# Three float32r products for each weight product, or one plain float32 product: a decoder step on one Trainium2 core

## The chip, the cores and the metric

The kernel runs on one core of one Trainium2 chip. The metric is the device time of one execution in microseconds (us), the median of timed runs. The engines are TensorE (PE in the profile; PEld are its weight loads), VectorE (DVE), ScalarE (ACT), GpSimd (POOL) and SyncE (SP), whose queue issues the transfers from memory.

## What is computed

One layer of a hybrid decoder for a prompt of 512 tokens and for 8 sequences of 8 new tokens, 576 tokens in all, width 1024, everything in float32. Cut to what matters here:

```python
def swiglu(h, w_in, w_out):                       # w_in 1024 x 5632, w_out 2816 x 1024
    g, u = jnp.split(h @ w_in, 2, axis=-1)
    return (jax.nn.silu(g) * u) @ w_out

def decoder_layer(x, c, mixer, ln_g, ln_b, w_ada, b_ada, f1_in, f1_out, f2_in, f2_out, w_o):
    mod = (jax.nn.silu(c) @ w_ada + b_ada).reshape(c.shape[0], N_ADA, 1, D_MODEL)
    sh1, sc1, g1, sh2, sc2, g2, sh3, sc3, g3 = [mod[:, i] for i in range(N_ADA)]
    h = x * (1.0 + sc1) + sh1
    x = layer_norm(DEEPNORM_ALPHA * x + FFN_RES * g1 * swiglu(h, f1_in, f1_out), ln_g[0], ln_b[0])
    h = x * (1.0 + sc2) + sh2
    mixed, state = mixer(h)                       # h @ w_qkv (1024 x 3072), rotary, two attentions
    x = layer_norm(DEEPNORM_ALPHA * x + g2 * (mixed @ w_o), ln_g[1], ln_b[1])
    h = x * (1.0 + sc3) + sh3
    x = layer_norm(DEEPNORM_ALPHA * x + FFN_RES * g3 * swiglu(h, f2_in, f2_out), ln_g[2], ln_b[2])
    return x, state
```

The mixers are a dilated window attention (8 heads of 64) and a differential attention (4 heads of 128), over the prompt and, for the 8 sequences, over 2048 cached positions each. Keys and values of the new tokens are outputs as well.

## The kernel before

Activations lie with the width on the partitions: `xT` holds 8 blocks of 128 x 576. Each weight product works on chunks of a weight matrix (128 rows by 1024 or 1408 values per partition) that SyncE loads into the two slots of `w32`.

**High and low parts.** Each weight product is made of three float32r products. ScalarE copies a loaded chunk into `whi` with type float32r (`split_hi`, line 257). VectorE subtracts that from the chunk and has the low part `wlo` (`split_lo`, line 263). The activations are split in the same way, into `hhi` and `hlo` for the modulated input (`modulate_scalar`, lines 361 to 378, `modulate_vector`, lines 349 and 354) and into `ffhi` and `fflo` for the gate's output (lines 648 and 670). TensorE then adds up whi by xhi, whi by xlo and wlo by xhi in PSUM:

```python
for n, (w, x) in enumerate(((wh, xhi), (wh, xlo), (wl, xhi))):
    for h in range(2):
        m = pe.matmul(ps[:, banks + h, 0:TH], w, x[:, kk, h * TH:(h + 1) * TH],
                      start=(kk == 0 and n == 0), stop=(kk == kall - 1 and n == 2))
```

TH is 288, half of the 576 tokens (line 290, `chunk_products`; line 272, `block_products`, for the first pair of chunks, where block after block of the input is taken as it gets ready).

**Stages, in order.** (1) Start: tokens are turned, the first modulation vectors are made from `w_ada` (`ada_products`, line 714). (2) Feed-forward 1 in: 44 chunks of 8 blocks, a gate chunk and an up chunk per step of 128 inner columns. ScalarE takes the silu of the gate sum from PSUM (line 641), VectorE multiplies with the up sum (line 663). The first seven steps also hold the rest of the ada products, two groups each. (3) Feed-forward 1 out: 16 chunks of 11 blocks, two for each of 8 output blocks d. VectorE adds the result to `xT` (lines 507 to 518), and TensorE sums mean and variance (lines 416 to 438). (4) The norm, then modulation 2: `normalise` (line 327), `centre` (line 314). (5) Head sums (`qkv_tensor`, line 932): six groups g of 512 columns, four chunks each. The activations are the loaded operand here and the weights run through, 512 columns a product, for five token tiles (four of 128, one of 64). Groups 0, 1, 3 and 4 (`ROTS`) are queries and keys: VectorE rotates their sums out of PSUM (`rotate`, lines 979 to 991), TensorE turns them (`turn_rot`, line 898), ScalarE copies them to `QT` or `KT` (line 949). Groups 2 and 5 are values, copied by ScalarE (line 953). The sums use six banks of PSUM in turn, the turned tiles two. (6) Attention, an order written out by hand over 8 sequences of 8 quarters. (7) `mix_*`: the norm of the sample heads (lines 1557 to 1589) and the split of the attention output `QT`. (8) The mixers' projection with `w_o`: 8 chunks of 8 blocks. (9) Norm, modulation 3, feed-forward 2 in and out, norm, and the output turned back.

**What sets the order.** Each engine runs its own list of instructions and waits on semaphores. A chunk goes through `w_..._landed`, `w_..._hi`, `w_..._lo` and `w_..._used`: the load of a chunk waits until its predecessor in the slot has been split, the split until the predecessor has been used, TensorE for the low part. VectorE and ScalarE therefore have splits between their other work, at places fixed in the code.

## Time and profile before

| | |
|---|---|
| median of 3 timed runs | 1707.53 us (1699.67 to 1707.74) |
| the profiled execution | 1696.01 us |
| its span, first to last instruction | 1694.2 us |
| mean granted TensorE clock | 0.963 |
| TensorE busy | 1521.1 us (90%) |
| TensorE weight loads busy | 1332.2 us (79%) |
| VectorE busy | 666.9 us (39%) |
| ScalarE busy | 510.0 us (30%) |
| GpSimd busy | 65.7 us (4%) |
| the chain that ended last, by engine | TensorE 77%, DMA 6%, VectorE 5%, ScalarE 3% |
| moved by DMA | 245.71 MB, 145 GB/s in the mean |

The busy times are sums over the whole span, and matmuls are pipelined: a matmul's record is longer than the step from its start to the next one's. A row of the timeline merges neighbouring records of one line and form ("x8"). Idle time is told beside what ended it, and a granted clock of 1.00 is 2.4 GHz and 0.50 is 1.2 GHz.

### The profile page before, as it was taken

How to read it: one execution, taken by the hardware profiler on the slowest of the kernel's cores; microseconds unless marked ns; L12 is line 12 of the kernel's file. 1: busy time of each engine (PE TensorE's matmuls, PEld its weight loads, DVE VectorE, ACT ScalarE, POOL GpSimd, SP SyncE). 2: the span in 40 equal slices, each digit the busy share in tenths (PEclk: the TensorE clock that was granted, in tenths of full speed). 3: DMA queues.
4: the chain of work that ended last, by engine and by line, in shares of the span. 5: the costliest groups of instructions: out<-in, count | busy, mean ns of one | idle time of the engine just before them, and what ended most of it. 6: DMA issues, size and time to landing. Idle time of an engine off the chain costs nothing.

```text
span 1694.2 us, 31954 instructions
## 1 busy us (share of the span) xinstructions
PE 1521.1 (90%) x12575; PEld 1332.2 (79%) x12575; DVE 666.9 (39%) x1333; ACT 510.0 (30%) x835; POOL 65.7 (4%) x162
## 2 busy tenths in 40 slices
PE   4899999989998999878888878877899999989996
PEld 2788999989996767655655555546799999989995
DVE  0322323322435523345555545645642322322334
ACT  2422222221123222234444344443342222221122
POOL 0100000000002000000000000000010000000000
PEclk8899999989998999989999999987989999999998
DMA  9994222223222232378899998863212222223211
GB/s 335 388 317 128 75 87 80 81 81 86 77 70 77 66 118 75 101 217 264 265 279 265 260 274 253 269 209 101 75 50 87 75 86 84 76 71 101 82 57 57
DMA packets 212323, 245.71 MB, mean 145 GB/s; under 512 B 8512, under 2 KB 152378, under 8 KB 209155
## 3 DMA queue, kind: packets, MB, share of 16 engines
q1 hardware_dynamic: 212226, 244.42, 47.1%
q8 instruction: 61, 1.00, 0.2%
q14 instruction: 36, 0.29, 0.1%
HBM read 237.31 MB, written 7.08 MB: 144 GB/s over the span
## 4 chain that ended last, share of the span: by engine, by line
PE 77%; DMA 6%; DVE 5%; SPq 4%; issue 4%; ACT 3%; ACTq 0%; DVEq 0%
PE ps L290 52%; PE ps L932 10%; DMA kv<-in_cache_diff_k_dram 3%; PE ps L1274 2%; DMA wada<-in_w_ada_dram 2%; PE ps L1221 2%; SPq L1138 2%; PE ps L1233 2%; PE ps L714 2%; PE ps L1317 2%; PE ps L272 2%; SPq L1118 2%; DVE PP L1450 1%; DVE KC L1442 1%; PE ps L1292 1%
## 5 line engine op out<-in xcount | busy, mean ns | idle before, releaser
L257 ACT ACTIVATE whi<-w 128x1024 fp32r<-128x1024 f32 (+1 forms) x152 | 170.9, 1128 | 777.6 <-PE ps L290 663.6
L263 DVE TENSOR_TENSOR wlo<-w,whi 128x1024 fp32r<-128x1024 f32 (+1 forms) x152 | 199.8, 1317 | 413.4 <-ACT whi L257 412.9
L290 PE MATMUL ps<-hhi,whi 128*128 128x288 f32 x1472 | 317.9, 298 | 9.1 <-DVE wlo L263 5.4
L290 PE MATMUL ps<-hhi,wlo 128*128 128x288 f32 x1472 | 316.3, 297 | 0.0
L290 PE MATMUL ps<-hlo,whi 128*128 128x288 f32 x1472 | 316.1, 296 | 0.0
L290 PEld LDWEIGHTS ps<-hhi,whi 128*128 128x128 f32 x1472 | 238.0, 190 | 15.3 <-DVE wlo L263 6.2
L290 PEld LDWEIGHTS ps<-hlo,whi 128*128 128x128 f32 x1472 | 238.1, 189 | 0.0
L290 PEld LDWEIGHTS ps<-hhi,wlo 128*128 128x128 f32 x1472 | 238.1, 189 | 0.0
L290 PE MATMUL ps<-ffhi,whi 128*128 128x288 f32 x704 | 152.5, 299 | 12.3 <-DVE wlo L263 12.3
L1221 PEld LDWEIGHTS ps<-ident,kv 128*128 128x128 f32 (+1 forms) x896 | 97.5, 145 | 74.4 <-issue 58.0
L290 PE MATMUL ps<-fflo,whi 128*128 128x288 f32 x704 | 151.7, 297 | 0.0
L290 PE MATMUL ps<-ffhi,wlo 128*128 128x288 f32 x704 | 151.7, 297 | 0.0
L1221 PE MATMUL ps<-ident,kv 128*128 128x128 f32 (+1 forms) x896 | 120.7, 275 | 31.9 <-DMA kv<-in_cache_diff_k_dram 16.0
L290 PEld LDWEIGHTS ps<-ffhi,whi 128*128 128x128 f32 x704 | 114.7, 191 | 13.1 <-issue 13.1
L290 PEld LDWEIGHTS ps<-fflo,whi 128*128 128x128 f32 x704 | 114.8, 191 | 0.0
L290 PEld LDWEIGHTS ps<-ffhi,wlo 128*128 128x128 f32 x704 | 114.6, 191 | 0.0
L663 DVE TENSOR_TENSOR tmp<-tmp,ps 128x576 f32<-128x576 f32 x44 | 33.2, 755 | 202.7 <-PE ps L290 201.2
L1442 DVE COPY KC<-ps 128x512 f32<-128x512 f32 (+2 forms) x128 | 75.4, 589 | 95.1 <-PE ps L1221 66.0
L1274 PE MATMUL ps<-kv,PTd 128*32 128x128 f32 (+1 forms) x1792 | 67.3, 282 | 49.8 <-ACT PTd L1396 31.8
L1368 ACT ACTIVATE KC<-ps 128x512 f32<-128x512 f32 (+2 forms) x128 | 65.2, 509 | 141.0 <-PE ps L1221 141.0
L932 PE MATMUL ps<-whi,hhi 128*128 128x512 f32 (+1 forms) x240 | 96.7, 403 | 8.4 <-ACT hlo L361 5.5
L1274 PEld LDWEIGHTS ps<-kv,PTd 128*32 128x32 f32 (+1 forms) x1792 | 45.5, 111 | 67.3 <-ACT PTd L1396 32.1
(197 smaller groups left out, 1695.3 us busy)
## 6 DMA issues: line engine op xcount, KB each, us to landing
w<-in_ffn_w_in_dram SPq DMA_DIRECT2D x88, 512.0 KB, 3.8
wada<-in_w_ada_dram SPq DMA_DIRECT2D x18, 2048.0 KB, 13.2
kv<-in_cache_diff_k_dram SPq DMA_DIRECT2D x128, 256.0 KB, 4.8
kv<-in_cache_diff_v_dram SPq DMA_DIRECT2D x128, 256.0 KB, 3.6
w<-in_ffn_w_out_dram SPq DMA_DIRECT2D x32, 704.0 KB, 4.7
w<-in_w_qkv_dram SPq DMA_DIRECT2D x24, 512.0 KB, 3.6
kv<-in_cache_win_k_dram SPq DMA_DIRECT2D x16, 768.0 KB, 6.1
kv<-in_cache_win_v_dram SPq DMA_DIRECT2D x16, 768.0 KB, 8.8
```

Of the source, the lines that this page charges most:

```text
L257: nc.scalar.activation(whi[:, slot, 0:w], w32[:, slot, 0:w], ACT.Copy).then_inc(ph.hi, 1)
L263: nc.vector.tensor_tensor(wlo[:, slot, 0:w], w32[:, slot, 0:w], whi[:, slot, 0:w].bitcast(F32), ALU.subtract).then_inc(ph.lo, 1)
L272: m = nc.tensor.matmul(ps[:, banks + h, 0:TH], w, x[:, kk, h * TH:(h + 1) * TH], start=(kk == 0 and n == 0), stop=(kk == kall - 1 and n == 2))
L290: m = pe.matmul(ps[:, banks + h, 0:TH], w, x[:, kk, h * TH:(h + 1) * TH], start=(kk == 0 and n == 0), stop=(kk == kall - 1 and n == 2))
L714: m = pe.matmul(ps[32 * j:32 * j + 32, 4 + i % 2, 0:256], cT[:, k, :], wada[n % 4][:, k % 4, j * 256:(j + 1) * 256], start=(k == 0), stop= ...
L932: m = pe.matmul(ps[0:n, qkv_bank(g, t), :], x[:, kk, t * P:t * P + n], w, start=(kk == 0 and n3 == 0), stop=(kk == DB - 1 and n3 == 2))
L1118: page = [eng.value_load(pages[0:1, ds(b * NPAGE + tile + k, 1)], min_val=0, max_val=diff_k.shape[1] - 1) for k in range(n)]
L1138: eng.dma_start(slot[:, k, :], src).then_inc(s, 16)
L1221: mm = pe.transpose(ps[:, f % 2, k * kw:(k + 1) * kw], kv(c % 2)[0:kw, k, f * P:(f + 1) * P], ident[0:kw, 0:kw])
L1274: mm = pe.matmul(ps[32 * f:32 * f + 32, 4, 0:P], PTd[0:kw, tile, 32 * f:32 * f + 32], kv(2 + c % 2)[0:kw, k, f * P:(f + 1) * P], start=(ti ...
L1368: eng.activation(KC[:, f, 0:w], ps[:, 0, 0:w], ACT.Copy).then_inc(sem("d_kca"), 1)
L1442: eng.tensor_copy(KC[:, f, 0:w], ps[:, 1, 0:w]).then_inc(sem("d_kcv"), 1)
```

## The change

All weight products are made in plain float32, one product in place of three, straight from the loaded chunk. `w32`, `whi` and `wlo` with two slots each give way to one tile `wt` of four slots, and the splits on ScalarE and VectorE are gone, for the weights and for the activations (`h`, `ff` and `QT` are used as they are). One count of used chunks, `w_used`, runs through the whole kernel, and the load of a chunk waits for the use of the one four before it.

```diff
-        w32, o = place("w32", [P, 2, WCH])
-        whi, o = place("whi", [P, 2, WCH], F32R)
-        wlo, treg = place("wlo", [P, 2, WCH], F32R)
+        wt, wend = place("wt", [P, SLOTS, WCH])
...
         def load_chunk(ph, c, slot, src, nk):
+            if not isinstance(c, int) or ph.base + c >= SLOTS:
+                nc.sync.wait_ge(sem("w_used"), ph.base + c - (SLOTS - 1))
+            dst = wt[:, slot, 0:ph.width].rearrange("p (k n) -> p k n", k=nk)
+            nc.sync.dma_start(dst, src).then_inc(sem(f"w_landed{slot}"), 16)
...
+        def block_products(slot, k, x, kk, kall, banks, hf):
+            return nc.tensor.matmul(ps[:, banks + hf, 0:TH], wt[:, slot, k * P:(k + 1) * P], x[:, kk, hf * TH:(hf + 1) * TH],
+                                    start=(kk == 0), stop=(kk == kall - 1))
...
         def modulate_vector(st):
             if st > 0:
                 normalise(st - 1, 0)
                 normalise_samples(st - 1)
+                for d in range(1, DB):
+                    if d >= CENTRED:
+                        centre(st - 1, d)
+                    normalise(st - 1, d)
```

Before the output projections of the feed-forwards TensorE no longer waits for the last split. It waits for the last but one product of gate and up, and for the last one only at the last block of the second chunk:

```diff
+                    if n_half == 2 and d == 0 and hh == 1:
+                        hooks[nk_chunk - 1] = lambda: pe.wait_ge(sem("ffn_mul"), (st // 2 + 1) * FB)
+                    if n_half == 2 and d == 0 and hh == 0:
+                        pe.wait_ge(sem("ffn_mul"), (st // 2 + 1) * FB - 1)
+                        pe.wait_ge(sem("ffn_silu"), (st // 2 + 1) * FB)
```

In the first pair of chunks the second half of the tokens (with the samples, whose input now comes straight from GpSimd) follows four blocks behind the first (`LATE = 4`), not two.

In the head sums ScalarE copies every sum out of PSUM, queries and keys into a new tile `raw`, and VectorE rotates from `raw`. The bank is free with the copy. The turns on TensorE stand behind the chunks by the table `TURNS` instead of three and two behind the second and third:

```diff
+        TURNS = ((0, 1), (2,), (3, 4), ())
...
-                                for x, w, n3 in ((hhi, wh, 0), (hlo, wh, 1), (hhi, wl, 2)):
-                                    m = pe.matmul(ps[0:n, qkv_bank(g, t), :], x[:, kk, t * P:t * P + n], w,
-                                                  start=(kk == 0 and n3 == 0), stop=(kk == DB - 1 and n3 == 2))
+                                m = pe.matmul(ps[0:n, qkv_bank(g, t), :], h[:, kk, t * P:t * P + n], wt[:, c, k * QW:(k + 1) * QW],
+                                              start=(kk == 0), stop=(kk == DB - 1))
...
+            def copy_out(g, t):
                 n = tokens(t)
                 tile_summed(eng, g, t)
+                if g in VS:
+                    eng.activation(V[0:n, VS.index(g), t, :], ps[0:n, qkv_bank(g, t), :], ACT.Copy).then_inc(sem("vout"), 1)
+                else:
+                    r = ROTS.index(g) * (PT_ + 1) + t
+                    if r >= PT_ + 1:
+                        eng.wait_ge(sem("raw_read"), r - PT_)
+                    eng.activation(raw[0:n, t, :], ps[0:n, qkv_bank(g, t), :], ACT.Copy).then_inc(sem("raw_out"), 1)
             for g in range(6):
+                for t in range(PT_ + 1):
+                    copy_out(g, t)
+                if g in ROTS:
                     for t in range(PT_ + 1):
+                        copy_turned(g, t)
```

GpSimd waits for the last rotation (`raw_read`, 20) before it clears `QP` for the attention. At the mixers' projection `mix_pair` takes the place of `mix_tensor` and of the first two output blocks:

```diff
+            pe.wait_ge(sem("d_out"), 4 * NB)
+            pe.wait_ge(sem("p_out"), HEADS)
+            for half in range(2):
+                for d in range(2):
+                    if half == 0:
+                        wait_chunk(pe, wo, d, d)
+                    for k in range(4 * half, 4 * half + 4):
+                        for hf in range(2):
+                            m = block_products(d, k, QT, k, DB, 2 * d, hf)
+                    if half == 0 and d == 0:
+                        pe.wait_ge(sem("m_sq"), 1)
+                        pe.matmul(ps[:, 5, 0:4 * NSM], one_v[:], tmp[:, 0, 0:4 * NSM], start=True, stop=True).then_inc(sem("m_mean"), 1)
+                    if half == 1:
+                        m.then_inc(sem("w_used"), 1)
+                if half == 0:
+                    pe.wait_ge(sem("m_rms"), 1)
+                    pe.wait_ge(sem("r_rms"), 4)
```

The order on TensorE there, before (`On` is the last turned sample output, `one_v` the mean of the squares, `hhi` and `hlo` the parts of the attention output):

```order
L1329 MATMUL ps<-ident,On 128x128 [waits d_on]
L1557 MATMUL ps<-tmp,one_v 128x256 [waits m_sq]
L290 MATMUL ps<-hhi,whi 128x288 [waits m_hlo,w_o_lo]
L290 MATMUL ps<-hhi,whi 128x288
L290 MATMUL ps<-hlo,whi 128x288 x2
L290 MATMUL ps<-hhi,wlo 128x288 x2
L290 MATMUL ps<-hhi,whi 128x288 [waits m_hlo]
```

And with the change:

```order
L1229 MATMUL ps<-ident,On 128x128 [waits d_on]
L254 MATMUL ps<-QT,wt 128x288 [waits w_landed0,p_out,d_out]
L254 MATMUL ps<-QT,wt 128x288 x7
L1468 MATMUL ps<-tmp,one_v 128x256 [waits m_sq]
L254 MATMUL ps<-QT,wt 128x288 [waits w_landed1]
L254 MATMUL ps<-QT,wt 128x288 x7
L254 MATMUL ps<-QT,wt 128x288 [waits r_rms,m_rms]
L254 MATMUL ps<-QT,wt 128x288 x15
```

Sixteen products of window heads moved ahead of the wait for the norm of the others, and the mean of squares stands between them.

The order on ScalarE from modulation 2 into the head sums, with the change (the first group's sums, its turned tiles, then the second group):

```order
L326 ACTIVATE h<-xT,modT 128x512 [waits step_nrm,fused]
L326 ACTIVATE h<-xT,modT 128x512 [waits step_nrm] x7
L874 ACTIVATE raw<-ps 128x512 [waits qkv_sum] x4
L874 ACTIVATE raw<-ps 64x512 [waits w_used]
L864 ACTIVATE QT<-ps 128x4x128 [waits qk_turned] x4
L864 ACTIVATE QT<-ps 128x4x64 [waits qk_turned]
L874 ACTIVATE raw<-ps 128x512 [waits raw_read,qkv_sum] x4
L874 ACTIVATE raw<-ps 64x512 [waits raw_read,w_used]
```

The copies of queries and keys from PSUM are new on this engine, and the 24 splits that stood between the turned tiles are gone.

## Rows read from the trace of the kernel before

**Rows 1.** The page: the chain that ended last, shares of the span by line.

```profile
PE ps L290 52%; PE ps L932 10%; DMA kv<-in_cache_diff_k_dram 3%; PE ps L1274 2%; DMA wada<-in_w_ada_dram 2%; PE ps L1221 2%; SPq L1138 2%; PE ps L1233 2%; PE ps L714 2%; PE ps L1317 2%; PE ps L272 2%; SPq L1118 2%; DVE PP L1450 1%; DVE KC L1442 1%; PE ps L1292 1%
```

**Rows 2.** Stretches: length, busy PE, PEld, DVE, ACT, POOL, granted clock, DMA share, GB/s.

```profile
363.60:368.30 4.70, 0.03 (x1) 0.06 (x1) 2.56 (x3) 4.04 (x5) 0.00 (x0) 0.55 0.00 0
...
514.80:528.60 13.80, 6.32 (x51) 3.87 (x50) 11.32 (x19) 6.22 (x9) 2.49 (x2) 0.73 0.40 135
528.60:714.40 185.80, 179.15 (x800) 138.44 (x800) 77.29 (x118) 46.32 (x64) 7.76 (x10) 0.97 0.24 80
714.40:1152.90 438.50, 346.81 (x4064) 236.67 (x4064) 228.89 (x734) 189.56 (x433) 31.70 (x110) 0.96 0.86 254
1152.90:1160.10 7.20, 1.24 (x3) 0.52 (x3) 7.13 (x10) 6.24 (x11) 0.00 (x0) 0.50 0.00 0
...
1217.50:1231.90 14.40, 8.24 (x54) 5.59 (x46) 12.16 (x20) 6.80 (x12) 2.49 (x2) 0.73 0.13 38
...
1519.50:1524.10 4.60, 0.00 (x0) 0.01 (x1) 2.51 (x3) 4.06 (x5) 0.00 (x0) 0.68 0.00 0
...
1668.00:1694.20 26.20, 12.69 (x90) 9.83 (x80) 16.50 (x29) 10.43 (x16) 0.00 (x0) 0.74 0.26 90
```

**Rows 3.** The chain in order of time: start, length, what.

```profile
53.20 12.68 PE ps L272 x93
...
75.90 1.86 PE ps L714 x32
...
582.76 20.74 PE ps L932 x90
...
1248.98 269.06 PE ps L290 x2016
```

**Rows 4.** Groups by line, the first of the three products of each kind.

```profile
L290 PE MATMUL ps<-hhi,whi 128*128 128x288 f32 x1472 | 317.9, 298 | 9.1 <-DVE wlo L263 5.4
...
L290 PE MATMUL ps<-ffhi,whi 128*128 128x288 f32 x704 | 152.5, 299 | 12.3 <-DVE wlo L263 12.3
...
L932 PE MATMUL ps<-whi,hhi 128*128 128x512 f32 (+1 forms) x240 | 96.7, 403 | 8.4 <-ACT hlo L361 5.5
```

**Rows 5.** TensorE's timeline, plain float32 products: starts of lines 416, 1317 and followers.

```profile
450.20 1.02 PE L416 MATMUL ps<-tmp,one_h 128*128 128x512 f32 x2
451.06 0.33 PE L417 MATMUL ps<-tmp,one_h 128*128 128x64 f32 x2
...
1086.86 2.42 PE L1317 MATMUL ps<-PTp,VH 128*128 128x512 f32 x8
1089.12 0.60 PE L1221 MATMUL ps<-ident,kv 128*128 128x128 f32 x4
...
1088.47 0.70 PE L1317 MATMUL ps<-PTp,VH 128*128 128x256 f32 x3
```

**Rows 6.** Timeline of the second norm, to the first head-sum product.

```profile
525.13 0.81 ACT L372 ACTIVATE hhi<-xT,modT 128x512 fp32r<-128x512 f32 x1 [0.32 <-DVE xT L327]
...
528.66 0.77 PE L932 MATMUL ps<-whi,hhi 128*128 128x512 f32 x1 [5.49 <-ACT hlo L361]
```

**Rows 7.** Three short stretches for the granted clock, columns as in rows 2.

```profile
528.60:534.70 6.10, 6.04 (x14) 4.79 (x15) 6.03 (x10) 4.39 (x7) 0.00 (x0) 0.50 0.01 3
...
1228.50:1237.80 9.30, 9.05 (x35) 8.40 (x36) 9.16 (x15) 6.90 (x11) 0.09 (x1) 0.50 0.00 0
745.00:765.00 20.00, 18.23 (x188) 12.02 (x187) 10.84 (x32) 8.79 (x21) 1.28 (x5) 1.00 1.02 268
```

**Rows 8.** Starts of two rotations on VectorE in the head sums.

```profile
585.40 0.68 DVE L979 TENSOR_TENSOR rab<-ps,ropet 128x512 f32<-128x512 f32 x1
...
587.64 0.69 DVE L979 TENSOR_TENSOR rab<-ps,ropet 128x512 f32<-128x512 f32 x1
```

**Rows 9.** Timeline from the last sample head to the mixers' projection.

```profile
1152.72 0.19 DVE L1507 TENSOR_TENSOR QT<-part,ps 128x32 f32<-128x32 f32 x1
...
1160.08 0.85 PE L290 MATMUL ps<-hhi,whi 128*128 128x288 f32 x2 [5.45 <-DVE wlo L263]
```

More of the change, by code:

```diff
@@ L14 @@
 F32 = mybir.dt.float32
-F32R = mybir.dt.float32r
 I32 = mybir.dt.int32
@@ L51 @@
 WCH = HB * P
+SLOTS = 4
 DENSE = 512
@@ L227, in build @@
         class Weights:
-            def __init__(self, name, chunks, width, before, run=0):
-                self.chunks, self.width, self.before, self.base = chunks, width, before, run * chunks
-                self.landed = [sem(f"{name}_landed{slot}") for slot in range(2)]
-                self.hi, self.lo, self.used = sem(name + "_hi"), sem(name + "_lo"), sem(name + "_used")
-        in1 = Weights("w_in", 2 * FB, DB * P, None)
-        out1 = Weights("w_out", 2 * DB, HB * P, in1)
-        qkv = Weights("w_qkv", 24, 2 * QW, out1)
@@ L236, in build @@
-        wo = Weights("w_o", DB, DB * P, qkv)
-        in3 = Weights("w_in", 2 * FB, DB * P, wo, run=1)
-        out3 = Weights("w_out", 2 * DB, HB * P, in3, run=1)
-        def load_chunk(ph, c, slot, src, nk):
-            if not (isinstance(c, int) and c < 2):
-                nc.sync.wait_ge(ph.lo, ph.base + c - 1)
-            elif ph.before:
-                nc.sync.wait_ge(ph.before.lo, ph.before.base + ph.before.chunks - 1 + c)
-            dst = w32[:, slot, 0:ph.width].rearrange("p (k n) -> p k n", k=nk)
-            nc.sync.dma_start(dst, src).then_inc(ph.landed[slot], 16)
@@ L248, in split_hi @@
-        def split_hi(ph, c, slot):
-            n = c // 2 * 16 if isinstance(c, int) else (c - slot) * 8
-            nc.scalar.wait_ge(ph.landed[slot], 8 * ph.base + n + 16)
-            if not (isinstance(c, int) and c < 2):
-                nc.scalar.wait_ge(ph.used, ph.base + c - 1)
-            elif ph.before:
-                nc.scalar.wait_ge(ph.before.used, ph.before.base + ph.before.chunks - 1 + c)
-            w = ph.width
-            nc.scalar.activation(whi[:, slot, 0:w], w32[:, slot, 0:w], ACT.Copy).then_inc(ph.hi, 1)
@@ L284, in chunk_products @@
-                if halves:
-                    pe.wait_ge(sem(halves[0]), halves[1] + kk + 1)
-                wh = whi[:, slot, k * P:(k + 1) * P]
-                wl = wlo[:, slot, k * P:(k + 1) * P]
-                for n, (w, x) in enumerate(((wh, xhi), (wh, xlo), (wl, xhi))):
-                    for h in range(2):
-                        m = pe.matmul(ps[:, banks + h, 0:TH], w, x[:, kk, h * TH:(h + 1) * TH],
-                                      start=(kk == 0 and n == 0), stop=(kk == kall - 1 and n == 2))
@@ L440, in project_tensor @@
             for d in range(DB):
+                if n_half == 1 and d < 2:
+                    if d == 0:
+                        mix_pair()
+                    continue
                 if d >= 2:
@@ L565, in project_scalar @@
             eng.activation(stat[:, 60:61], stat[:, 5:6], ACT.Sqrt)
-            for c in range(0 if n_half == 2 else 2, n):
-                split_hi(ph, c, c % 2)
-                if n_half == 2 and c >= 11:
-                    for d in {11: (0, 1), 12: (2, 3), 13: (4,), 14: (), 15: (5,)}[c]:
-                        square(d)
-                if n_half == 1 and c == 7:
-                    for d in range(5):
-                        square(d)
-            if after:
-                split_hi(after, 0, 0)
-            for d in (6,) if n_half == 2 else (5, 6):
+            for d in range(DB):
                 square(d)
-            if after:
-                split_hi(after, 1, 1)
-            square(DB - 1)
             eng.wait_ge(sem("step_mq"), st + 1)
@@ L634, in body @@
             def body(j, par):
-                last = isinstance(j, int) and j == FB - 1
-                if not last:
-                    split_hi(ph, 2 * j + 2, 0)
-                eng.wait_ge(ph.used, ph.base + 2 * j + 1)
+                eng.wait_ge(sem("w_used"), ph.base + 2 * j + 1)
                 if not (isinstance(j, int) and j < 2):
@@ L666, in body @@
                     ada_vector(MODS_AHEAD + j - 1)
-                if not last:
-                    split_lo(ph, 2 * j + 3, 1)
-                eng.wait_ge(sem("ffn_ffhi"), ffn * FB + j + 1)
-                eng.tensor_tensor(fflo[:, ds(j, 1), :].rearrange("p a t -> p (a t)"), tmp[:, 2 + par, :],
-                                  ffhi[:, ds(j, 1), :].rearrange("p a t -> p (a t)").bitcast(F32),
-                                  ALU.subtract).then_inc(sem("ffn_fflo"), 1)
-            pairs(eng, FB, body, tail=1, head=ADA_PAIRS if ffn == 0 else 1)
+            pairs(eng, FB, body, head=ADA_PAIRS if ffn == 0 else 1)
         def ffn_loads(ffn, ph_in, ph_out, w_in, w_out):
```

301 lines of the change are left out of this document (103 added, 198 removed).

## Prediction

> **What bounds the kernel now.** I read the page's busy times and its chain first. TensorE is busy for 1521 of 1694 us, and the chain that ended last lies on it for 77%: 52% in the weight products of line 290 and 10% in those of line 932 [rows 1]. VectorE and ScalarE are busy for 39% and 30% and hold 5% and 3% of the chain. So what the change does to TensorE's own time counts first, and relief of the two others counts only where TensorE stands waiting for them.
>
> The stretches show where that is [rows 2]. Outside the attention (714.4 to 1152.9) and the start, TensorE is idle for 4.7 and 4.6 us before the output projections of the feed-forwards, for 7.5 and 6.2 at the norms, 6.6 in the head sums, 6.0 before the mixers' projection and 13.5 at the end: 49 us. Hardly more can come back there from any relief of the other engines. The attention has idle time too, but the change puts no instruction into it and takes none out.
>
> The chain in order of time gives the pace of the products [rows 3]. 2016 of them, of 288 columns each, take 269.06 us: 0.1335 each. 90 of 512 columns take 20.74 with the last one's tail, 0.23 each, and I take 0.2275 without it. The groups [rows 4] give the counts: 1472 + 704 blocks and halves in line 290, each with three products, and 64 more in line 272 (two first pairs of 32). That is 3 x 2240 = 6720 products of 288 columns and 3 x 240 = 720 of 512. At these paces they cost 897 + 164 = 1061 us.
>
> **What one float32 product costs.** The change makes one plain float32 product of every three: 2240 of 288 columns and 240 of 512. The trace has such products on the full array, outside the weight work [rows 5]. Each instruction shows as two records. Line 416 has 512 columns; it starts at 450.20 and its follower at 451.06: 0.86 us, or 1.68 ns a column. The last two products of line 1317, 256 and 128 columns, start at 1088.47 and the follower at 1089.12: 0.65 us, 1.69 ns a column. The three float32r products cost 3 x 0.1335 / 288 = 1.39 ns a column. The weight loads do not show as a cost of their own there. For 288 columns I take 1.685 ns a column, 0.485 us, between those two. The bounds are 0.480 below, just under the cheaper row, and 0.508 above, from line 1317 as a whole: 1086.86 to 1089.12 is 2.26 us for 1280 columns, 1.77 ns each. For 512 columns I take 0.86. The new product time is 2240 x 0.485 + 240 x 0.86 = 1086 + 206 = 1293 us, 232 more than before.
>
> Those rows exclude a cheap float32 product in the stretches that they cover. The Trainium skill ("Perfetto Trace Analysis", section Engine Utilization, footnote 1) gives the array's rate as "÷2 for FP32_LOW_HIGH", half and not a quarter. By it the 2480 products would take about 646 us instead of 1293, and the kernel would get faster. The rows contradict it for this form, and the sum goes by the rows.
>
> **The change, stage by stage** (us; lengths from [rows 2] and, for the starts at 53.20 and 1248.98, from [rows 3]).
> - Up to 53.2: the same transfers and products. 0.
> - 53.2 to 368.3, feed-forward 1 in: 315.1 now. The first pair has 32 products, 15.5, the other 42 chunks 672, 325.9. What stays is 14 groups of ada products at 1.86 [rows 3] and the first silu, 27.4 together. The stop of 4.7 before the output projection goes: no split stands there any more, the weights lie ready in their slots, and the last block of `ff` is needed only 21 blocks on, some 20 us later. 368.8. **+53.7.**
> - 368.3 to 514.8, out: 146.5 now, of which about 3 is lost by half clock behind the stop. 352 x 0.485 + 2.6 for the statistics = 173.3. **+26.8.**
> - 514.8 to 528.6, norm: the first head-sum product waits for the second low part and starts at 528.66 [rows 6]. Now it needs only what is today the second high part, started by ScalarE at 525.13 and ended at 525.94. **-2.7.**
> - 528.6 to 714.4, head sums: 185.8 now. 240 x 0.86 = 206.4, 80 transposes at 0.11 = 8.7, and 3 for the half clock at its start, which stays [rows 7]. The 12 us that are over today are waits for splits and copies, and I cost what remains of them at nothing. The cover: a chunk lasts 10 x 0.86 = 8.6 us and its load is issued three chunks ahead. A tile's copy by ScalarE (0.6 us) and its rotation (2.24 us from 585.40 to 587.64, [rows 8]) come to 14 us for five tiles, in a group of 36. ScalarE has a new order there, five sums out and then five turned tiles, and VectorE waits for the copy; if that cover fails, see the second rival. 218.1. **+32.3.**
> - 714.4 to 1152.9, attention: 0. GpSimd's new wait for the last rotation ends a group (36 us) before its work starts, and the loads of masks and keys wait for what they did.
> - 1152.9 to 1217.5, mixers' projection: 64.6 now. The last sample head is written at 1152.72 to 1152.91, the first product starts at 1160.08 [rows 9]. Afterwards 16 products of the window heads (7.8 us) start at once, and the square, mean, root, reciprocal and scale of the others run under them. That chain is late next: today it takes until about 1159, and the products end at 1160.7, so no stop. 128 x 0.485 = 62.1, plus 3 of half clock, plus 2.6. 67.7. **+3.1.**
> - 1217.5 to 1249.0, norm and first pair: TensorE starts some 2 us earlier, after one normalise and one scale. But the first float32 products run at half clock, which lasts for 9.3 us here [rows 7], at 0.97 each. VectorE's pace falls to centre and normalise (1.4 a block) and is no longer above TensorE's. I get 33.3 for 31.5. **+1.8.**
> - 1249.0 to 1524.1, feed-forward 2 in with its stop of 4.6: 275.1 now; 325.9. **+50.8.**
> - 1524.1 to 1668.0, out: 143.9 now; 173.3. **+29.4.**
> - The end: 0. All other splits and subtractions lay beside TensorE's work and give nothing more.
>
> The sum is +195.2: 232 of product time less 37, some 27 of it idle time and the rest in the half-clock stretches behind the stops that go. The profiled execution took 1696.0 (span 1694.2), so 1891.2. The median of the three timed runs, 1707.5, is 0.7% above the profiled one, and the lowest 0.2%. I take 0.3% above: **1896 us**, some 11% slower. 0.5% (about 8 us) is what a measurement of this kernel can tell from no change.
>
> **The rivals.**
> 1. *Faster: a float32 product costs two records at the pace of one float32r product each.* It decides below 0.41 us for 288 columns: 1293 less the 195 of the sum, over 2667 products' worth of 288 columns. At 2 x 0.1335 and 2 x 0.23 the products take 598 + 110 = 708, 585 fewer, and the kernel 1306. For it: each is two records, not three or four. Against: both starts in [rows 5]. 2 in 100. (The footnote named above comes out on this side.)
> 2. *The new hand-over in the head sums stops TensorE.* The sums leave PSUM through ScalarE, which also copies turned tiles in a fixed order, and those wait for VectorE. If TensorE stood for a copy and a rotation at each of 20 rotated tiles, that is 20 x 2.84 = 57: 1953. Against: 14 us of such work in a group of 36. 5 in 100.
> 3. *Half clock through the product stages.* Behind quiet spots the granted clock is 0.50 for 6 to 9 us [rows 7]. If sparser products kept it there, the 1293 us would double: 3190. Against: 745 to 765 us holds plain float32 work with gaps, at clock 1.00 [rows 7]. 2 in 100. A later recovery alone, 6 us at each of five places, would cost 15 and lies in the range.
> 4. *The cost lies at its upper bound,* 0.508: +52, 1948. For it: line 1317 as a whole. Against: that figure holds the late start of its first record. 6 in 100.
>
> My forecast has 85 in 100.
>
> **How the numbers follow.** The low end, 1872: 0.480 a product gives -11, a third of the idle time that I leave in place some -7, and the timed median may lie with the profiled run (-5). The high end, 1935: two thirds of the way to 0.508 (+35), or half of rival 2, and a few us of spread. Rivals 1 and 3 lie outside, 2 and 4 mostly, about 15 in 100. Faster by over 0.5% is rival 1: 0.02. Within 0.5% would need a product at 0.41 just so: 0.01. Slower: 0.97.
>
> **What would show it.** Right: some 4480 records of 128x288 in place of 6720, 0.242 us from start to start; feed-forward 2 in lasting about 326 us at clock 1.00; no stop before the output projections; TensorE above 77% of the chain; head sums near 218 us; attention still 438. Wrong: a pair of records under 0.41 or over 0.51 us, a clock under 1.00 inside a feed-forward, waits of TensorE for ScalarE in the head sums over 10 us, or an attention stage that moved by more than 5.

## The result: 11% slower

| | before | with the change |
|---|---|---|
| median of 4 timed runs | 1707.63 us (1699.67 to 1709.42) | 1903.38 us (1893.88 to 1904.57) |
| ratio, 95% interval | | 1.1144 [1.1094, 1.1195] |
| profiled execution, span | 1696.01, 1694.2 | 1902.25, 1900.5 |
| mean granted TensorE clock | 0.963 | 0.977 |

The page after the change: busy times, the chain by engine and by line, and three groups of products (busy us, mean ns of one, then the idle time before them and what ended it).

```profile
PE 1753.1 (92%) x10095; PEld 1234.5 (65%) x10095; DVE 414.9 (22%) x1102; ACT 309.8 (16%) x624; POOL 61.1 (3%) x162
...
PE 81%; DMA 8%; SPq 4%; DVE 3%; issue 3%; ACT 1%; ACTq 0%; DVEq 0%
PE ps L254 58%; PE ps L847 11%; DMA kv<-in_cache_diff_k_dram 3%; SPq L1037 2%; PE ps L1121 2%; DMA wada<-in_w_ada_dram 2%; PE ps L1174 2%; SPq L1017 2%; PE ps L631 2%; DMA kv<-in_cache_win_k_dram 1%; PE ps L1217 1%; PE ps L1133 1%; PE ps L1192 1%; DVE PP L1350 1%; ACT PTd L1296 1%
...
L254 PE MATMUL ps<-h,wt 128*128 128x288 f32 x2816 | 689.8, 408 | 2.2 <-ACT h L326 1.9
...
L254 PE MATMUL ps<-ff,wt 128*128 128x288 f32 x1408 | 342.7, 406 | 0.0
...
L847 PE MATMUL ps<-wt,h 128*128 128x512 f32 (+1 forms) x480 | 216.6, 603 | 3.1 <-ACT h L326 3.1
```

The splits are gone: VectorE's busy share fell from 39% to 22% and ScalarE's from 30% to 16%. That bought little beside what the products cost, because the chain that ended last hardly lay on these two engines. It lay on TensorE for 77% and now does for 81%. The weight products, lines 290 and 932 in [rows 1], are lines 254 and 847 here, and went from 62% of the span to 69%. The 2816 + 1408 + 256 records of 288 columns and the 480 of line 847 are the two records of each of 2240 + 240 products.

The stretches of the changed kernel, divided where the prediction's terms are divided (some of them taken together); columns as in [rows 2]:

```profile
53.00:421.10 368.10, 368.10 (x1811) 279.96 (x1808) 18.22 (x35) 18.39 (x31) 2.16 (x7) 1.00 0.40 128
421.10:605.30 184.20, 179.10 (x807) 138.48 (x805) 27.67 (x62) 7.47 (x13) 1.34 (x2) 0.99 0.24 70
605.30:830.70 225.40, 225.33 (x560) 90.90 (x560) 47.05 (x90) 32.16 (x56) 7.55 (x10) 0.99 0.22 67
830.70:1279.40 448.70, 350.56 (x4064) 239.96 (x4064) 229.17 (x734) 190.44 (x433) 31.88 (x110) 0.95 0.86 249
1279.40:1347.00 67.60, 67.52 (x326) 52.18 (x326) 24.91 (x55) 5.32 (x10) 0.00 (x0) 0.98 0.23 64
1347.00:1374.40 27.40, 23.16 (x107) 16.27 (x99) 12.75 (x22) 9.72 (x13) 8.64 (x10) 0.88 0.07 20
1374.40:1700.40 326.00, 326.00 (x1344) 255.44 (x1345) 15.83 (x21) 15.16 (x23) 0.00 (x0) 1.00 0.24 71
1700.40:1900.50 200.10, 186.84 (x847) 145.75 (x845) 36.74 (x76) 14.78 (x23) 0.00 (x0) 0.97 0.20 59
1275.60:1282.40 6.80, 5.33 (x39) 3.75 (x40) 4.76 (x8) 0.42 (x1) 0.00 (x0) 0.50 0.92 249
1354.10:1360.90 6.80, 5.00 (x11) 3.60 (x12) 6.70 (x12) 4.23 (x6) 2.17 (x2) 0.50 0.00 0
```

TensorE has no idle time left in the two feed-forward-in stages (368.10 of 368.10 and 326.00 of 326.00). Their granted clock is 1.00, so nothing but TensorE's own products sets their length. What the product costs is seen in one row of its timeline inside feed-forward 2, over 138 records of line 254 (durations, then the first and the last start):

```profile
L254 PE MATMUL ps<-h,wt x414: 406/406/406, 1399.7 to 1499.9; 128*128 128x288 f32 x138
```

413 steps take 100.2 us: 0.2426 a record, 0.485 a product. (The row puts the records in three forms of 138 each; one form is shown.) Three float32r products cost 0.400.

The stops went where the change says. First the new stage border, from `h` to `ff` in feed-forward 2, then the samples' last head and the mixers' projection (start, length; in brackets the idle time before and its releaser):

```profile
1698.70 1.86 PE L254 MATMUL ps<-h,wt 128*128 128x288 f32 x7
1700.40 1.86 PE L254 MATMUL ps<-ff,wt 128*128 128x288 f32 x7
1700.80 0.75 DVE L586 TENSOR_TENSOR ff<-tmp,ps 128x576 f32 x1 [14.77 <-PE ps L254]
...
1279.24 0.19 DVE L1407 TENSOR_TENSOR QT<-part,ps 128x32 f32<-128x32 f32 x1
1279.48 5.56 PE L254 MATMUL ps<-QT,wt 128*128 128x288 f32 x16 [0.56 <-DVE QT L1407]
1284.88 0.59 PE L1468 MATMUL ps<-tmp,one_v 128*128 128x256 f32 x2
```

At 1700.40 TensorE reads the first blocks of `ff` while VectorE is still to write the last one; before, it stood still for 4.7 and 4.6 us there. The mixers' projection starts 0.24 us after the last head, where it was 7.4 [rows 9].

### The profile page after: what moved, and what is told of

It reads as the page before. It is cut to its first block, busy times and chain, and to the rows that moved or that the text cites. A ratio compares the mean times of both kernels' runs of the same rounds, so it can differ in the third digit from the quotient of the medians.

```text
span 1900.5 us, 26284 instructions
## 1 busy us (share of the span) xinstructions
PE 1753.1 (92%) x10095; PEld 1234.5 (65%) x10095; DVE 414.9 (22%) x1102; ACT 309.8 (16%) x624; POOL 61.1 (3%) x162
## 4 chain that ended last, share of the span: by engine, by line
PE 81%; DMA 8%; SPq 4%; DVE 3%; issue 3%; ACT 1%; ACTq 0%; DVEq 0%
PE ps L254 58%; PE ps L847 11%; DMA kv<-in_cache_diff_k_dram 3%; SPq L1037 2%; PE ps L1121 2%; DMA wada<-in_w_ada_dram 2%; PE ps L1174 2%; SPq L1017 2%; PE ps L631 2%; DMA kv<-in_cache_win_k_dram 1%; PE ps L1217 1%; PE ps L1133 1%; PE ps L1192 1%; DVE PP L1350 1%; ACT PTd L1296 1%
## 5 line engine op out<-in xcount | busy, mean ns | idle before, releaser
L254 PE MATMUL ps<-h,wt 128*128 128x288 f32 x2816 | 689.8, 408 | 2.2 <-ACT h L326 1.9
L254 PEld LDWEIGHTS ps<-h,wt 128*128 128x128 f32 x2816 | 535.5, 191 | 155.6 <-issue 7.8
L254 PE MATMUL ps<-ff,wt 128*128 128x288 f32 x1408 | 342.7, 406 | 0.0
L254 PEld LDWEIGHTS ps<-ff,wt 128*128 128x128 f32 x1408 | 267.2, 190 | 74.0 <-issue 0.5
L847 PE MATMUL ps<-wt,h 128*128 128x512 f32 (+1 forms) x480 | 216.6, 603 | 3.1 <-ACT h L326 3.1
L847 PEld LDWEIGHTS ps<-wt,h 128*128 128x128 f32 (+1 forms) x480 | 83.1, 181 | 126.3 <-issue 126.1
L254 PE MATMUL ps<-QT,wt 128*128 128x288 f32 x256 | 64.4, 413 | 0.6 <-DVE QT L1407 0.6
L1133 PE MATMUL ps<-KC,QB 128*32 128x512 f32 (+2 forms) x512 | 57.8, 522 | 3.8 <-ACT KC L1268 3.4
L254 PEld LDWEIGHTS ps<-QT,wt 128*128 128x128 f32 x256 | 49.3, 194 | 14.6 <-DVE QT L1407 0.9
L1192 PE MATMUL ps<-KT,QP 128*128 (+4 forms) x128 | 48.1, 459 | 0.0
```

The lines of the kernel that those rows point to most:

```text
L254: return nc.tensor.matmul(ps[:, banks + hf, 0:TH], wt[:, slot, k * P:(k + 1) * P], x[:, kk, hf * TH:(hf + 1) * TH], start=(kk == 0), stop= ...
L847: m = pe.matmul(ps[0:n, qkv_bank(g, t), :], h[:, kk, t * P:t * P + n], wt[:, c, k * QW:(k + 1) * QW], start=(kk == 0), stop=(kk == DB - 1))
L1133: mm = pe.matmul(ps[32 * f:32 * f + 32, 2, 0:w], QB[:, m, f, :], KC[:, f, 0:w], start=True, stop=True, tile_position=(0, 32 * f))
L1192: pe.matmul(ps[:, 5, 0:w], QP[:, h, q % 2, :], KT[:, ds(b, 1), 0:w].rearrange("p a t -> p (a t)"), start=True, stop=True).then_inc(sem("p_ ...
```

## The experiments

Eight more kernels ran, two of them repeats, in two groups on one chip each; each group shares its runs of the kernel before (median 1705.02, 11 runs, and 1704.20, 11 runs). The lengths of the stages in us, each from the start of one TensorE record to the start of the next. "In", "out" and "head sums" begin with their first product, "norm" with the first product of `tmp` with `sel`, "attention" with the last record of the head sums, and "projection" with the turn of the last sample output:

| | in 1 | out 1 | norm | head sums | attention | projection | norm | in 2 | out 2 | span | without attention |
|---|---|---|---|---|---|---|---|---|---|---|---|
| before | 315.1 | 152.5 | 7.8 | 185.3 | 438.0 | 71.1 | 5.5 | 295.6 | 149.7 | 1694.2 | 1256.2 |
| before_again | 315.0 | 152.3 | 8.0 | 184.9 | 446.6 | 69.6 | 5.9 | 294.9 | 151.5 | 1700.7 | 1254.1 |
| the change | 368.1 | 179.8 | 4.5 | 224.7 | 448.4 | 74.1 | 3.3 | 344.5 | 179.8 | 1900.5 | 1452.1 |
| after_again | 367.8 | 179.8 | 4.5 | 224.5 | 444.6 | 74.2 | 3.3 | 344.5 | 179.8 | 1895.0 | 1450.4 |
| wide_tail | 368.2 | 179.8 | 4.5 | 217.3 | 442.2 | 74.1 | 3.3 | 344.5 | 179.8 | 1887.4 | 1445.2 |
| three_r | 307.8 | 149.8 | 4.5 | 175.6 | 449.5 | 74.3 | 3.3 | 284.6 | 149.8 | 1671.0 | 1221.5 |
| rot_psum | 367.8 | 179.8 | 4.5 | 224.3 | 439.8 | 74.7 | 3.3 | 344.8 | 179.8 | 1891.5 | 1451.7 |
| mix_wait | 367.8 | 179.8 | 4.5 | 224.9 | 441.7 | 79.4 | 4.3 | 344.7 | 179.8 | 1898.5 | 1456.8 |
| before_one | 375.0 | 181.6 | 7.0 | 235.4 | 444.5 | 81.4 | 5.5 | 354.7 | 181.9 | 1938.7 | 1494.2 |
| early_out | 308.7 | 149.8 | 7.0 | 185.1 | 443.3 | 70.3 | 6.5 | 290.2 | 149.8 | 1682.5 | 1239.2 |

The start (51.2 to 53.4) and the end (20.3 to 20.6) complete the span. "In 2" begins in this table with its first pair of chunks, which are the earlier 18 us or so of it. The attention is told apart because it moves by itself, as the first pair of runs shows.

### Both kernels once more: does the attention belong to the change?

> The kernel before, once more, for the attention stage alone (from the last head-sum product to the last sample head): 438.5 us in the profile shown. Theory A (the stage's length varies with its transfers from one execution to the next): it lies anywhere between 438 and 450 here. Theory B (the change made the stage longer, by its placement of tiles): it lies within 2 us of 438.5. Product pace 0.1335 us for 288 columns again.

> The changed kernel, once more. The attention stage was 448.7 us in its profile. Theory A (variation with the transfers): 438 to 450, not the same as before. Theory B (placement): within 2 us of 448.7. Either way 0.485 us from one float32 product of 288 columns to the next, and head sums of 225.4 us within 1 us.

before_again took 1702.5 us, after_again 1896.8. The attention of the kernel before, and of the changed one, in these second profiles:

```profile
712.30:1159.40 447.10, 354.27 (x4064) 243.05 (x4064) 228.56 (x734) 190.03 (x433) 31.68 (x110) 0.94 0.85 249
```

```profile
828.90:1273.90 445.00, 350.40 (x4065) 239.25 (x4064) 228.82 (x734) 190.06 (x433) 31.69 (x110) 0.95 0.85 252
```

The same kernel, before, had 438.5 in [rows 2] and has 447.1 here. The changed one has 448.7 and 445.0. So theory B fails in both runs. Over the ten profiles the stage lies between 438.0 and 449.5, with no order by kernel: the four with the old structure have 443.1 in the mean, the six with the new one 444.4. It is the stage that the transfers fill (DMA share 0.85). So the 10 us by which it grew between the two first profiles need no effect of the change, though one of a us or two cannot be excluded, and what makes the stage vary was not isolated. Without it each kernel repeats within 2.1 us, and the head sums repeat within 0.4 us.

### wide_tail: all weight loads of the head sums of one width

In the head sums the activation is the operand that TensorE loads as weights: four tiles of 128 tokens and one of 64. This kernel loads 128 tokens for the fifth tile too and ignores half the rows of the result.

```diff
-m = pe.matmul(ps[0:n, qkv_bank(g, t), :], h[:, kk, t * P:t * P + n], wt[:, c, k * QW:(k + 1) * QW],
+m = pe.matmul(ps[:, qkv_bank(g, t), :], h[:, kk, t * P + n - P:t * P + n], wt[:, c, k * QW:(k + 1) * QW],
...
-eng.activation(raw[0:n, t, :], ps[0:n, qkv_bank(g, t), :], ACT.Copy).then_inc(sem("raw_out"), 1)
+eng.activation(raw[0:n, t, :], ps[P - n:P, qkv_bank(g, t), :], ACT.Copy).then_inc(sem("raw_out"), 1)
```

> The changed kernel, but in the head sums the last token tile is loaded 128 columns wide (tokens 448 to 575, its useful sums then in the upper 64 partitions) in place of 64. Theory 1: the 7 us by which the head sums were longer than forecast come from the switches between 128 and 64 loaded columns, two a chunk: steps of 0.52 and 0.48 in place of 0.43 us, 0.34 us for each of 24 chunks. Then all steps inside a chunk are 0.43, the head sums take 217 us in place of 225.4 and the kernel 8 us less. Rival: the long steps come from the change of PSUM bank or of token tile, whatever its width: 225 us, no change of time.

1893.05 us (1889.17 to 1901.33, 6 runs), ratio 1.1124 [1.1086, 1.1161], which by itself does not part it from the change. The stage does. Its window, to be held against 605.30:830.70 above, and 120 records of its chain:

```profile
605.80:823.70 217.90, 217.89 (x560) 99.90 (x560) 47.07 (x90) 32.15 (x55) 7.50 (x10) 0.99 0.23 69
```

```profile
707.30 51.70 PE ps L847 x120
```

The same 120 records of the changed kernel:

```profile
710.23 53.55 PE ps L847 x120
```

217.9 for 225.4, while the same number of products writes even more rows. The timeline of the weight loads shows the place. The changed kernel at a fifth tile (load of 64 columns) and back, then wide_tail, then the kernel before at its own first load of 64:

```profile
735.08 0.19 PEld L847 LDWEIGHTS ps<-wt,h 128*64 128x64 f32 x2 [0.76 <-issue]
735.56 0.14 PEld L847 LDWEIGHTS ps<-wt,h 128*64 128x64 f32 x1 [0.29 <-issue]
735.99 0.14 PEld L847 LDWEIGHTS ps<-wt,h 128*64 128x64 f32 x1 [0.29 <-issue]
736.94 0.30 PEld L847 LDWEIGHTS ps<-wt,h 128*128 128x128 f32 x2 [0.81 <-issue]
737.47 0.19 PEld L847 LDWEIGHTS ps<-wt,h 128*128 128x128 f32 x1 [0.24 <-issue]
```

```profile
735.23 0.19 PEld L847 LDWEIGHTS ps<-wt,h 128*128 128x128 f32 x1 [0.24 <-issue]
735.66 0.19 PEld L847 LDWEIGHTS ps<-wt,h 128*128 128x128 f32 x1 [0.24 <-issue]
736.09 0.19 PEld L847 LDWEIGHTS ps<-wt,h 128*128 128x128 f32 x1 [0.24 <-issue]
```

```profile
601.49 0.19 PEld L932 LDWEIGHTS ps<-wlo,hhi 128*128 128x128 f32 x1
601.72 0.13 PEld L932 LDWEIGHTS ps<-whi,hhi 128*64 128x64 f32 x1
601.95 0.14 PEld L932 LDWEIGHTS ps<-whi,hlo 128*64 128x64 f32 x1
```

With loads of one width a load starts every 0.43 us, under the product before the one that it serves. Where the width changes, the first load of the new width comes late (0.76 and 0.81 idle before it, in place of 0.24). The four steps around the two changes take 0.522, 0.480, 0.523 and 0.533 us in place of 0.429 each, 0.34 us together. Not every chunk has all four: counted record by record over the 24 chunks, the first two come 24 times, the third 23 and the fourth 15 times, and what they have over 0.429 is 7.2 us in all (0.4 of it, four of the fourth steps, stays in wide_tail). (The expectation's 0.34 for each of 24 chunks, 8.2, was one us too much.) Loading one width gave back 7.5. So the rival in the expectation falls: bank and token tile change in wide_tail as before, and the long steps do not come. The whole time came out 10 us lower where 8 were expected, which the spread of the runs does not resolve.

before_one below shows the same steps in the old structure, and three_r, with float32r, does not: its records go on every 0.23 us across the change, as those of the kernel before do. Why a float32 load is not run ahead there stays open.

### three_r: the changed structure with three float32r products

Everything is as changed (four slots, no splits, the new hand-over), but each product outside the mixers' projection is three float32r products again. The kernel leaves out the low parts: the three are alike, and they take a constant tile `wc` in place of the loaded weights. Chunks are still loaded and waited for, and each product still loads its operand into TensorE. So only its time means something.

```diff
+wc, _ = place("wc", [P, QW], F32R)
...
-return nc.tensor.matmul(ps[:, banks + hf, 0:TH], wt[:, slot, k * P:(k + 1) * P], x[:, kk, hf * TH:(hf + 1) * TH],
-                        start=(kk == 0), stop=(kk == kall - 1))
+for n in range(3):
+    m = nc.tensor.matmul(ps[:, banks + hf, 0:TH], wc[:, 0:P], x[:, kk, hf * TH:(hf + 1) * TH],
+                         start=(kk == 0 and n == 0), stop=(kk == kall - 1 and n == 2))
```

> The changed kernel's structure (four slots, no splits, late waits, sums through ScalarE) with three float32r products in place of one float32 product, all but in the mixers' projection, and with a constant tile as the weight operand; every chunk is still loaded and waited for. What the products compute is left out. Theory (TensorE's product time is all of the loss, 232 us, and the structure gives some 37 back): 2112 x (0.485 - 0.4005) = 178 and 240 x (0.86 - 0.68) = 43 us less than the changed kernel, so 1903 - 221 = 1682 us, some 25 faster than the kernel before (it keeps the float32 price, 11 us, in the projection). Rival 1 (the loss is partly in new waits of the structure): over 1700 us. Rival 2 (float32r products need the splits' pace to hide loads): stops in the feed-forwards at the chunk starts.

1671.76 us (1669.85 to 1675.63, 4 runs), ratio 0.9816 [0.9775, 0.9858].

```profile
51.30:359.10 307.80, 307.80 (x2514) 294.68 (x2511) 18.24 (x35) 18.39 (x31) 2.16 (x7) 1.00 0.48 156
513.40:689.60 176.20, 176.02 (x800) 136.87 (x800) 47.11 (x90) 32.34 (x56) 7.63 (x11) 0.99 0.27 85
1216.20:1500.80 284.60, 284.24 (x2113) 284.02 (x2114) 23.05 (x33) 22.71 (x32) 8.27 (x10) 0.99 0.28 81
```

This splits the change in two. Outside the attention it is 34.7 us faster than before (1221.5 for 1256.2), and that with the projection's 128 products in float32, 10.9 us dearer. So the structure gives 45.6 us with float32r products. By the table that is 11.0 in feed-forward 2 in with its first pair, 9.7 in the head sums, 7.7 in the mixers' projection (10.9 taken off), 7.3 in feed-forward 1 in, 5.5 in the two norms, 2.7 in the first output and 1.8 at the start, which is not the structure's for certain. Against the changed kernel the stages from the first product on are 229.0 us shorter. The products account for 2112 x 0.085 + 240 x 0.1755 = 221.6 and the width changes for 7.2: 228.8. The expectation, 1682, was 10 us too high, 7 of which are the width changes that its sum left out. Rival 1 (over 1700) and rival 2 (stops in the feed-forwards) are not there: TensorE is busy for 307.80 of 307.80 us in the first.

### before_one: the old structure with one float32 product

```diff
-for n, (w, x) in enumerate(((wh, xhi), (wh, xlo), (wl, xhi))):
-    m = nc.tensor.matmul(ps[:, banks + h, 0:TH], w, x[:, kk, h * TH:(h + 1) * TH],
-                         start=(kk == 0 and n == 0), stop=(kk == kall - 1 and n == 2))
+m = nc.tensor.matmul(ps[:, banks + h, 0:TH], wh.bitcast(F32), xhi[:, kk, h * TH:(h + 1) * TH].bitcast(F32),
+                     start=(kk == 0), stop=(kk == kall - 1))
```

> The kernel before with one plain float32 product (high part by high part, read as float32) in place of its three; splits, slots, waits and order stay. The low parts' products are left out. Theory (the loss is TensorE's product time, whatever surrounds it): 232 more in products, 8 more for the width switches in the head sums, up to 10 less where a split now fits beside the longer products: 1705 + 230 = 1935 us, slower than the changed kernel by what its structure gives back, 30 to 45. The stop before each output projection stays, 4.7 us. Rival (in the old structure a longer product hides the splits' waits, so that the new structure is worth nothing): within 10 us of the changed kernel, 1900.

1941.05 us (1940.25 to 1941.77, 4 runs), ratio 1.1397 [1.1341, 1.1453].

```profile
421.00:426.30 5.30, 0.00 (x0) 0.00 (x1) 2.50 (x3) 4.69 (x5) 0.00 (x0) 0.69 0.00 0
615.00:851.00 236.00, 230.05 (x560) 92.23 (x560) 76.95 (x118) 46.30 (x63) 7.79 (x9) 0.97 0.20 64
```

The dear product in the old structure costs 238.0 us outside the attention (1494.2 for 1256.2), against 232.5 for products and 7.2 for width changes, 239.7. The splits stay, so the stop before the output projection stays too: TensorE is busy for 0.00 of 5.30 us. The kernel is 38 us slower than the changed one, within the 30 to 45 of the expectation, and 6 above its 1935. The rival (within 10 us of the changed kernel) falls. The two halves add up: the change costs +195.9 outside the attention, which is 239.7 for the products less 43.8, and the structure is worth 42.1 with float32 products (1494.2 less 1452.1) and 45.6 with float32r.

### rot_psum: rotations from PSUM again

The new copies of queries and keys by ScalarE are taken out; VectorE rotates from PSUM, and TensorE waits for that.

```diff
-pe.wait_ge(sem("raw_out"), ROTS.index(g0) * (PT_ + 1) + t0 + 1)
+pe.wait_ge(sem("raw_read"), ROTS.index(g0) * (PT_ + 1) + t0 + 1)
...
-eng.wait_ge(sem("raw_out"), r + 1)
+tile_summed(eng, g, t)
...
-src = raw[0:n, t, :].rearrange("p (h e) -> p h e", e=E // 2)
+src = ps[0:n, qkv_bank(g, t), :].rearrange("p (h e) -> p h e", e=E // 2)
```

> The changed kernel with the rotation reading queries and keys straight from PSUM, as before, and no copy through ScalarE. Theory: that part of the change is worth nothing, since a rotation (2.24 us) fits into the 7 us a tile of the group: head sums 225 us within 1, no change of time. Rival 1 (the copy frees the banks early and the change needs it): head sums longer, by up to 1.6 us a tile, 30 us. Rival 2 (ScalarE's order of copies held something back): shorter by some us.

1894.59 us (1893.24 to 1898.18, 4 runs), ratio 1.113 [1.1075, 1.1185]: not told from the change, whose interval overlaps it. The head sums:

```profile
604.10:828.90 224.80, 224.80 (x560) 90.64 (x560) 46.91 (x90) 20.18 (x35) 7.46 (x10) 0.99 0.21 67
```

ScalarE works 12 us less and the stage is as long as with the copies (224.8 for 225.4). TensorE is busy for all of it in both. The new way out of PSUM is neither a cost nor a gain here, as expected. Both rivals fall.

### mix_wait: the projection waits for the samples' norm again

```diff
+pe.wait_ge(sem("m_sq"), 1)
+pe.matmul(ps[:, 5, 0:4 * NSM], one_v[:], tmp[:, 0, 0:4 * NSM], start=True, stop=True).then_inc(sem("m_mean"), 1)
+pe.wait_ge(sem("m_rms"), 1)
+pe.wait_ge(sem("r_rms"), 4)
 for half in range(2):
```

> The changed kernel with the mixers' projection waiting for the norm of all heads before its first product (mean of squares first, then both waits, then all products). Theory: the sixteen early products hide the chain square, mean, root, reciprocal, scale, about 4.6 us from the last sample head; without them the first product starts 4.6 us later and the stage from the last turned sample to the next norm takes 79 us in place of 74.1, up to 2 more if the clock recovers later. Rival (the chain is shorter than the waits that follow anyway, step_xa or the loads): no change.

1902.33 us (1899.76 to 1910.18, 4 runs), ratio 1.1183 [1.1125, 1.1241]. The whole time does not part it from the change; the stages do, with 5.3 us more in the projection, 79.4 for the 79 expected, and 1.0 in the norm.

```profile
1270.67 0.19 DVE L1407 TENSOR_TENSOR QT<-part,ps 128x32 f32<-128x32 f32 x1
...
1273.23 1.75 DVE L1484 RECIPROCAL tmp<-tmp 128x256 f32<-128x256 f32 x1
1275.02 0.48 DVE L1486 SCALAR_TENSOR_TENSOR QT<-QT,stat,tmp 128x256 f32<-128x256 f32 x1
1275.56 2.77 PE L254 MATMUL ps<-QT,wt 128*128 128x288 f32 x5 [2.92 <-DVE QT L1486]
```

The chain of root, reciprocal and scale is 4.9 us of TensorE's time from the last head to the first product, 0.24 in the changed kernel, where it lies under 16 products. The half clock also lasts longer behind it. Here it holds from 1268 to 1280, 4.4 us beyond the first product; in the changed kernel it ends at 1282.4, 2.9 us beyond it:

```profile
1268.00:1280.00 12.00, 7.43 (x40) 4.66 (x32) 6.23 (x10) 0.98 (x3) 0.00 (x0) 0.50 0.43 110
```

### early_out: the kernel before without its stops

Part of the structure's gain needs no float32 product. This kernel is the one before, with three products and all splits, and takes away only the stops before the output projections. The first chunk of the output weights is split while the last up chunk runs, and TensorE waits for the last `fflo` only where it reads it.

```diff
+                    if n_half == 2 and d == 0:
+                        if hh == 0:
+                            pe.wait_ge(sem("ffn_silu"), (st // 2 + 1) * FB)
+                        pe.wait_ge(sem("ffn_fflo"), (st // 2 + 1) * FB - 1 + hh)
...
+                else:
+                    split_hi(nxt, 0, 0)
...
+                else:
+                    split_lo(nxt, 0, 0)
...
-            pe.wait_ge(sem("ffn_fflo"), FB)
...
-            pe.wait_ge(sem("ffn_fflo"), 2 * FB)
```

> The kernel before (three float32r products) with one edit: the first chunk of each output projection is split while the last up chunk of the feed-forward runs, and TensorE waits for the last block of the gate only before the second chunk. All sums are computed as before. Theory: the two stops of 4.7 and 4.6 us go, and with the first of them 3 us of half clock behind it: stages from the first product of the feed-forward to the end of its output projection shorter by 5 to 8 us each, 11 in all, 1694 us where the kernel before has 1705, and faster than both. Rival (ScalarE's copy of the last gate and the second chunk's split then come late): the stop moves behind the first output chunk, gain under 3 us.

1683.49 us (1673.30 to 1690.03, 6 runs), ratio 0.9877 [0.9833, 0.992]: faster than both kernels, by 1.2% against the one before, which is little but clear of the spread.

```profile
356.00:360.10 4.10, 4.10 (x33) 4.10 (x33) 1.46 (x1) 0.00 (x0) 0.00 (x0) 1.00 0.29 81
...
1508.00:1512.20 4.20, 4.20 (x33) 4.20 (x32) 1.59 (x1) 0.00 (x0) 0.00 (x0) 1.00 0.29 75
```

```profile
354.43 1.38 ACT L257 ACTIVATE whi<-w 128x1408 fp32r<-128x1408 f32 x1
355.83 1.62 DVE L263 TENSOR_TENSOR wlo<-w,whi 128x1408 fp32r<-128x1408 f32 x1 [5.31 <-ACT whi L257]
...
360.08 0.42 PE L290 MATMUL ps<-ffhi,whi 128*128 128x288 f32 x2
...
361.79 0.76 DVE L677 TENSOR_TENSOR fflo<-tmp,ffhi 128x576 fp32r<-128x576 f32 x1 [0.75 <-ACT ffhi L653]
```

The split of the output weights ends at 357.45, the first output product starts at 360.08, and the last low part is written from 361.79 on, under the products. In the kernel before TensorE stood still for 4.7 and 4.6 us [rows 2]. The granted clock fell during the stop, and the first products behind it ran at half clock:

```profile
368.30:374.30 6.00, 6.00 (x25) 6.00 (x26) 1.37 (x1) 0.00 (x0) 0.00 (x0) 0.50 0.85 232
1524.10:1528.00 3.90, 3.88 (x16) 3.90 (x17) 1.41 (x1) 0.00 (x0) 0.00 (x0) 0.50 0.70 198
```

In the new kernel the clock is 1.00 across both borders. The four feed-forward stages are 14.4 us shorter than in the first profile of before and 15.2 than in the second. The two stops account for 9.3 and the half of the 6.0 and 3.9 us at half clock for 5.0, 14.3 together. (Outside the attention all in all it is 17.0 and 14.9; 1.7 of the 17.0 is a shorter start.) The expectation was too low: 9.1 in the first pair of stages where it had 5 to 8, and 21 us in the median where it had 11. The interval of the ratio allows 14 to 29, so the part of the 21 that the stages do not explain is not resolved.

## Why the prediction was right, and where it was off

The forecast was 1896 us (1872 to 1935) and 1903.38 was measured, 0.4% more. The sign and the size came from the step that it leaned on. Outside the attention it said +195.2 and the profiles have +195.9. The closeness of that total is in part luck, as the terms show (predicted and measured length; measured from the stretches above):

| | predicted | measured |
|---|---|---|
| feed-forward 1 in | 368.8 | 368.1 |
| out and norm (173.3 and 11.1) | 184.4 | 184.2 |
| head sums | 218.1 | 225.4 |
| attention | 438.5 | 448.7 |
| mixers' projection | 67.7 | 67.6 |
| norm and first pair | 33.3 | 27.4 |
| feed-forward 2 in | 325.9 | 326.0 |
| out and end (173.3 and 26.2) | 199.5 | 200.1 |

- **The product's price: right.** 0.485 us was taken from one row of 512 columns and one of 256 + 128 [rows 5], and 0.485 it is. For 512 columns 0.86 was taken and 0.858 measured. Rivals 1 and 4 (0.267 and 0.508 us a product) fall with the same number. 1.68 ns a column at clock 1.00 (2.4 GHz) is four cycles a column. The Trainium skill ("Perfetto Trace Analysis", Engine Utilization, footnote 1) divides the array's rate by two for FP32_LOW_HIGH; for a whole float32 product the records contradict that, since it has a quarter of the rate. Each of its two records by itself has half, 0.2425 us for 288 columns or 0.84 ns a column, so the footnote may be meant for one of them. The Trainium skill ("FP8 and Floating Point Precision", TensorE Precision Notes) has four passes for true float32, and the time of a product agrees with that, though the trace shows two records and not four.
- **"The stop of 4.7 before the output projection goes": right** at both places, and with it the half clock behind it. In and out stages agree within 0.7 us.
- **Head sums, "I cost what remains of them at nothing": the term was 7.3 us short.** The waits for splits did go: TensorE is busy for 225.33 of 225.40 us. What was missing is a price of the product itself, the change of load width, 7.2 us. The product's price had been read from steps between loads of full width. One trace of the dearer step was there. The first of line 1317's records in [rows 5] follows loads of 32 columns, and it takes 0.53 us to the next start in place of 0.43, with the same late load:

```profile
1086.86 0.30 PEld L1317 LDWEIGHTS ps<-PTp,VH 128*128 128x128 f32 x2 [0.62 <-issue]
```

  The prediction took it for the late start of one record (rival 4) and not for a price that would come back in every chunk; by itself that one step does not show the cause. "80 transposes and 240 products" held in wide_tail, with 217.9 for 218.1.
- **Rival 2, TensorE waiting for the new hand-over: not there.** TensorE waits for ScalarE once, 3.1 us before the stage's first product (the idle time in line 847's group above), and rot_psum has the same length without the copies.
- **Mixers' projection: right,** 67.6 for 67.7. The moved products work as described ("no stop": 0.24 us after the last head), and mix_wait shows what the old order costs, 5 to 6 us. The half clock behind the last head covers 2.9 us of products, where the sum had 3 us as its cost, twice what 2.9 us at half clock lose.
- **Norm and first pair: 5.9 us too long.** The half clock was over-counted: it was priced as lasting 9.3 us, as in [rows 7], which loses 4.6, and it covers 5.0 us of products here (1355.90 to 1360.90), which loses 2.5. The other 4 us stand in the forecast without a source: its parts, a norm 2 us shorter than today's 11.1, 15.5 for the 32 products and 4.6 for the half clock, make 29, and it says 33.3.
- **"Attention: 0": nothing speaks against it, though by the text's own criterion ("moved by more than 5") it reads as wrong.** The criterion was too narrow. One profile had been read, and its attention, 438.0, is the shortest of ten, 6.5 us under the mean of the others. That may be about half of the 11.5 us by which the profiled execution of before lay under the median of its timed runs. The allowance of 0.3% for that was too small, and the prediction is low by about what it lacks.
- **Half clock inside the product stages, rival 3: not there.** 1.00 in both feed-forward-in stages.

The relief by the structure was put at 37 us (232 less 195). It is about 44 (239.7 less 195.9), and the 7 more (6 of them in the norm and first pair) happen to balance the width changes, which had no term. That is the luck in a total that is right to 1 us outside the attention.

## What to carry to other kernels

Where TensorE is busy for nine tenths of the time, price an edit first by its own instructions, start to start, from a row of the same type and form; here a float32 product costs 0.485 us against 0.400 for three float32r products of 288 columns, and the relief of the other engines (about 44 us in all) does not pay for 233. "The same form" includes the width of the weight load and of its neighbour. Where an edit joins a cost and a gain, run each half alone: of the gain here a third lay in the stops at two stage borders, and moving one split a step ahead takes these 15 us from the old kernel without the dear product. Whether the other 30 or so can be had without it was not tried. Before calling a stage moved, profile the same kernel twice: one stage differed by 9 us between two profiles of one kernel.
